# A hybrid encoder layer on eight cores: all TensorE products of the attention phase as 128 by 128 tiles

### What does the change do?

Every product of the attention phase is given 128 rows and 128 columns of weights, but for the four with the streams' states. Operands of 64 rows (trT, Sbf, s0b) get 64 rows of zeros. rot becomes a row of 256 columns of which 192 are written; a product takes the 128 columns from the wanted part on, and what lands on rows 64 to 127 is not read. The mask row becomes 128 rows, 127 of them zero. PT grows to 608 columns: a stream's exponentials are written 32 columns further for each stream, so that a window of 128 columns has them at the stream's own rows. Products for a stream then write all 128 rows, of which 32 are read. The streams' own keys are scored for all 128 keys, and a bias of -30000 (smask) makes the other streams' exponentials zero. The four AT products of the stream step become one. Further, the gains G are loaded three times instead of six and read with a repeated access, tri is kept as bf16 and loaded by POOL, and POOL fills rot, trT, Sbf, s0b and PT with zeros; TensorE, ACT and POOL wait once for these fills (pads_set). No item of the written order moves.

```diff
-    trT = sb(st, "trT", [64, 3, 2, 128], BF16)
+    trT = sb(st, "trT", [128, 3, 2, 128], BF16)
...
-    PT = sb(st, "PT", [128, 4, 512], BF16)
+    PT = sb(st, "PT", [128, 4, 608], BF16)
...
+    def rotated(u, j):
+        return rot[:, u % 4, 64 * j:64 * j + 128]
...
-            for j in range(6):
-                e.dma_start(out=G[:, j, :], in_=bc_rows((g_q if j < 2 else g_k).tensor, 0, 64)).then_inc(consts_in, 16)
+            for j in range(3):
+                e.dma_start(out=G[:, j, :], in_=bc_rows((g_k if j else g_q).tensor, 0, 64)).then_inc(consts_in, 16)
...
-                    mm = e.transpose(out=pT[0:64, (3 + j) * 128:(4 + j) * 128], in_=rot[:, u % 4, j, :], identity=ident[:, :])
+                    mm = e.transpose(out=pT[:, (3 + j) * 128:(4 + j) * 128], in_=rotated(u, j), identity=ident[:, :])
...
-                            e.matmul(pM, lhsT=rot[:, (u - 1) % 4, 1, :], rhs=vrp[:, (u - 1) % 4, 0, :], start=True, stop=False)
-                        e.matmul(pM, lhsT=rot[:, u % 4, 2, :], rhs=vrp[:, u % 4, 1, :], start=(t == 0), stop=True)
+                            e.matmul(pM, lhsT=rotated(u - 1, 1), rhs=vrp[:, (u - 1) % 4, 0, :], start=True, stop=False)
+                        e.matmul(pM, lhsT=rotated(u, 2), rhs=vrp[:, u % 4, 1, :], start=(t == 0), stop=True)
...
+                        e.matmul(pOR, lhsT=AT[:, v % 2, :], rhs=vrp[:, v % 4, 0, :], start=True, stop=False, skip_group_check=True)
                         for s in range(4):
                             own = slice(32 * s, 32 * s + 32)
-                            e.matmul(pOR[own, :], lhsT=AT[:, v % 2, own], rhs=vrp[:, v % 4, 0, :], start=True, stop=False,
-                                     tile_position=(0, 32 * s))
-                            mm = e.matmul(pOR[own, :], lhsT=trT[:, v % 3, 0, own], rhs=s0b[:, s, :], start=False, stop=True,
-                                          tile_position=(0, 32 * s))
+                            mm = e.matmul(pOR[own, :], lhsT=trT[:, v % 3, 0, own], rhs=s0b[:, s, :], start=False, stop=(s == 3),
+                                          skip_group_check=True, tile_position=(0, 32 * s))
...
-                        e.matmul(bank(b, 0, 256).rearrange("p (m q) -> p m q", m=2)[:, :, 0:64], lhsT=mrow[0:1, 0:128],
-                                 rhs=mrow[0:1, 128:256].rearrange("p (m q) -> p m q", m=2), start=True, stop=False, skip_group_check=True)
+                        e.matmul(bank(b, 0, 256).rearrange("p (m q) -> p m q", m=2)[:, :, 0:64], lhsT=mrow[:, 0:128],
+                                 rhs=mrow[:, 128:256].rearrange("p (m q) -> p m q", m=2), start=True, stop=False, skip_group_check=True)
...
-                        mm = e.matmul(psum[s:s + 32, b * 512:b * 512 + 64], lhsT=KT[:, h % 2, 32, s:s + 32], rhs=queries, start=True,
-                                      stop=True, tile_position=(0, s))
+                        mm = e.matmul(bank(b, 0, 64), lhsT=KT[:, h % 2, 32, :], rhs=queries, start=True, stop=True)
...
-                            if g == 0:
-                                mm = e.matmul(out, lhsT=PT[:, n % 4, c:c + 32], rhs=Vc[:, i % 2, k, 0:129],
-                                              start=(k == 0 and m == 0), stop=(i % 2 == 0 and k == 7 and m == 1), skip_group_check=True,
-                                              tile_position=(0, s))
-                            else:
-                                mm = e.matmul(out, lhsT=PT[rows, n % 4, c:c + 32], rhs=V[rows, h % 2, 32, 0:129], start=False,
-                                              stop=(m == 1), skip_group_check=True, tile_position=(s, s))
+                            mm = e.matmul(bank(ob, m * 129, (m + 1) * 129), lhsT=PT[:, n % 4, k * 64 + m * 32:k * 64 + m * 32 + 128],
+                                          rhs=Vc[:, i % 2, k, 0:129] if g == 0 else V[:, h % 2, 32, 0:129],
+                                          start=(g == 0 and k == 0 and m == 0), stop=(g == i % 2 and k == 7 * (1 - g) and m == 1),
+                                          skip_group_check=True)
...
+                    e.activation(out=PT[:, n % 4, s:s + w], in_=bank(b, 0, w), func=AF.Exp, scale=0.125,
+                                 bias=smask[:, i // 2:i // 2 + 1]).then_inc(exp_done, 1)
...
-                e.tensor_tensor(out=knb[:, u % 2, 0:n, :], in0=kn[:, 0:n, :],
-                                in1=G[:, 0:2 * n, :].rearrange("p (j c) d -> p j (c d)", c=2), op=ALU.mult).then_inc(knb_done, 1)
+                e.tensor_tensor(out=knb[:, u % 2, 0:n, :].rearrange("p j (c d) -> p j c d", c=2),
+                                in0=kn[:, 0:n, :].rearrange("p j (c d) -> p j c d", c=2),
+                                in1=bass.AP(G, 0, [[192, 128], [64, n], [0, 2], [1, 64]]), op=ALU.mult).then_inc(knb_done, 1)
...
             e.dma_start(out=mrow[:, :], in_=c_mrow).then_inc(mrow_in, 16)
+            e.dma_start(out=tri[:, :, :], in_=c_tri).then_inc(tri_in, 16)
             for k in range(0, 8, 2):
                 load_weights(0, k)
             e.memset(V[:, :, :, 128:130], 1.0)
             e.memset(Vc[:, :, :, 128:130], 1.0)
+            e.memset(rot[:, :, :], 0.0).then_inc(rot_set, 1)
+            e.memset(trT[:, :, :, :], 0.0)
+            e.memset(Sbf[:, :, :], 0.0)
+            e.memset(s0b[:, :, :], 0.0)
+            e.memset(PT[:, :, :], 0.0)
             e.memset(QT[:, :, :, :], 0.0).then_inc(pads_set, 1)
```

More of the change, by code:

```diff
@@ L453, in attention_phase @@
     epsr = sb(st, "epsr", [128, 2, NH])
-    tri = sb(st, "tri", [128, 2, 128])
+    tri = sb(st, "tri", [128, 2, 128], BF16)
     chn = sb(st, "chn", [64, 4, NH])
     ov = sb(st, "ov", [128, 1])
-    mrow = sb(st, "mrow", [1, 256], BF16)
-    G = sb(st, "G", [128, 6, 64])
+    mrow = sb(st, "mrow", [128, 256], BF16)
+    smask = sb(st, "smask", [128, 4])
+    G = sb(st, "G", [128, 3, 64])
     gsubs = sb(st, "gsubs", [128, 128])
@@ L472, in attention_phase @@
     s0h = sb(st, "s0h", [64, 4, 128])
-    s0b = sb(st, "s0b", [64, 4, 128], BF16)
+    s0b = sb(st, "s0b", [128, 4, 128], BF16)
     z = sb(st, "z", [128, 2, 960])
@@ L665, in stream_states @@
                 hold_shared(("MS", h))
-                e.matmul(pMS, lhsT=rot[:, u % 4, 1, :], rhs=vrs[:, :, :].rearrange("p s c -> p (s c)"), start=True, stop=True).then_inc(
+                e.matmul(pMS, lhsT=rotated(u, 1), rhs=vrs[:, :, :].rearrange("p s c -> p (s c)"), start=True, stop=True).then_inc(
                     x_filled, 1)
@@ L735, in tensor_engine @@
             q.wait_ge(mrow_in, 16)
+            q.wait_ge(pads_set, 1)
             for item in TENSOR:
@@ L782, in weights @@
                 q.wait_ge(pv_done, n - 3)
-                rows = slice(0, 128) if w == 512 else slice(32 * (i // 2), 32 * (i // 2) + 32)
-                e.activation(out=PT[rows, n % 4, 0:w], in_=psum[rows, b * 512:b * 512 + w], func=AF.Exp,
-                             scale=0.125).then_inc(exp_done, 1)
+                q.wait_ge(pads_set, 1)
+                s = 32 * (i // 2)
+                if kind == "P":
+                    e.activation(out=PT[:, n % 4, 0:w], in_=bank(b, 0, w), func=AF.Exp, scale=0.125).then_inc(exp_done, 1)
+                elif g == 0:
+                    e.activation(out=PT[:, n % 4, s:s + w], in_=bank(b, 0, w), func=AF.Exp, scale=0.125).then_inc(exp_done, 1)
+                else:
+                    q.wait_ge(consts_in, 16 * 15)
+                    e.activation(out=PT[:, n % 4, s:s + w], in_=bank(b, 0, w), func=AF.Exp, scale=0.125,
+                                 bias=smask[:, i // 2:i // 2 + 1]).then_inc(exp_done, 1)
             def key_scales(h, t):
@@ L894, in rotate @@
                 q.wait_ge(rt2_done, u + 1)
+                q.wait_ge(rot_set, 1)
                 if u >= 4:
@@ L898, in rotate @@
                         q.wait_ge(x_filled, SHARED["MS", (u - 4) // NOWN])
-                e.tensor_tensor(out=rot[:, u % 4, 0:n, :], in0=rt1[:, 0:n, :], in1=rt2[:, u % 2, 0:n, :], op=ALU.add).then_inc(rot_done, 1)
+                e.tensor_tensor(out=rot[:, u % 4, 0:64 * n].rearrange("p (j d) -> p j d", d=64), in0=rt1[:, 0:n, :], in1=rt2[:, u % 2, 0:n, :], op=ALU.add).then_inc(rot_done, 1)
             def gates(h, t):
@@ L923, in advance_state @@
                     q.wait_ge(Sbf_done, u)
-                    e.tensor_copy(out=S[:, :], in_=pM).then_inc(S_done, 1)
+                    e.tensor_copy(out=S[:, :], in_=pM[0:64, :]).then_inc(S_done, 1)
                 elif t < SAMP:
@@ L927, in advance_state @@
                     q.wait_ge(Sbf_done, u)
-                    e.scalar_tensor_tensor(out=S[:, :], in0=S[:, :], scalar=chn[:, 0, h:h + 1], in1=pM, op0=ALU.mult,
+                    e.scalar_tensor_tensor(out=S[:, :], in0=S[:, :], scalar=chn[:, 0, h:h + 1], in1=pM[0:64, :], op0=ALU.mult,
                                            op1=ALU.add).then_inc(S_done, 1)
@@ L931, in advance_state @@
                     q.wait_ge(ret_p_out, 16 * h)
```

(9 more changed lines are left out.)

30 lines of the change are left out of this document (14 added, 16 removed).

### What did one profiled run look like?

One profiled execution on the slowest core, in us unless ns is written; L12 is line 12 of the kernel. 1 busy time (PEld: TensorE's weight loads), 2 busy tenths in 40 slices (PEclk: granted clock), 3 DMA queues, 4 the chain that ended last, 5 costly groups with the idle time before them and its releaser, 6 DMA issues. The chain is left out here.

```text
span 2448.6 us, 60210 instructions; the slowest of 8 cores (2427.7 to 2448.6 us)
## 1 busy us (share of the span) xinstructions
PE 2214.1 (90%) x16706; PEld 1311.3 (54%) x16706; DVE 1454.0 (59%) x3998; ACT 1393.7 (57%) x3386; POOL 924.3 (38%) x1784
## 2 busy tenths in 40 slices
PE   2258999899999999999999999999879999999998
PEld 2113665566565566566666655655534555555444
DVE  4326766676765776776676676676244544444464
ACT  6524876677776777777777777777543111111164
POOL 1225455455554545555555554544200000000036
PEclk9998999999999999999999999999899999999999
DMA  8553336535535634543643542642592222232013
GB/s 264 196 126 85 83 85 106 82 67 115 95 72 91 103 78 101 96 84 88 115 81 82 107 85 68 112 90 54 66 194 60 43 40 38 31 48 30 1 45 118
DMA packets 203876, 215.77 MB, mean 88 GB/s; under 512 B 79200, under 2 KB 139872, under 8 KB 203424
## 3 DMA queue, kind: packets, MB, share of 16 engines
q0 software_dynamic: 113744, 82.13, 25.2%
q1 hardware_dynamic: 89808, 129.80, 17.7%
HBM read 248.65 MB, written 36.70 MB: 117 GB/s over the span
## 5 line engine op out<-in xcount | busy, mean ns | idle before, releaser
L616 PE MATMUL psum<-W,hT 128*128 128x512 bf16 (+1 forms) x3200 | 925.6, 380 | 70.7 <-DMA W<-w_in 36.1
L784 ACT ACTIVATE PT<-psum 128x512 bf16<-128x512 f32 (+1 forms) x1184 | 677.9, 586 | 201.2 <-PE psum L681 171.1
L708 PE MATMUL psum<-V,PT 128*128 128x129 bf16 x4352 | 430.6, 221 | 3.0 <-ACT PT L784 2.6
L681 PE MATMUL psum<-QTz,KT 128*128 128x256 bf16 x2176 | 422.3, 276 | 0.0
L708 PEld LDWEIGHTS psum<-V,PT 128*128 128x128 bf16 x4352 | 326.1, 99 | 175.8 <-issue 16.0
L616 PEld LDWEIGHTS psum<-W,hT 128*128 128x128 bf16 x3200 | 275.5, 99 | 147.4 <-issue 96.6
L1537 ACT ACTIVATE sgC<-psum 128x436 bf16<-128x436 f32 (+1 forms) x110 | 58.7, 534 | 397.0 <-PE psum L1448 397.0
L681 PEld LDWEIGHTS psum<-QTz,KT 128*128 128x128 bf16 x2176 | 182.2, 98 | 147.3 <-issue 5.4
L1598 DVE TENSOR_TENSOR x<-psum,x 128x1024 f32<-128x1024 f32 x136 | 166.4, 1224 | 89.7 <-PE psum L1462 88.4
L1071 POOL TENSOR_TENSOR rt<-z,sinT 128x192 f32<-128x192 f32 (+1 forms) x136 | 92.6, 681 | 256.8 <-ACT Eg L771 252.5
L1462 PE MATMUL psum<-Wd,actT 128*128 128x512 bf16 x748 | 181.6, 381 | 4.3 <-DVE x L1598 4.3
(11 more groups left out here) (156 smaller groups left out, 3724.9 us busy)
## 6 DMA issues: line engine op xcount, KB each, us to landing
hT<-hT_scr SPq DMA_DIRECT2D x128, 512.0 KB, 4.1
W<-w_in POOLq DMA_DIRECT2D x32, 512.0 KB, 6.4
KcT<-ckT POOLq DMA_DIRECT2D x64, 256.0 KB, 5.8
Vc<-cvp POOLq DMA_DIRECT2D x64, 256.0 KB, 7.6
xt<-x_own SPq DMA_DIRECT2D x17, 512.0 KB, 5.5
k_own<-kf SPq DMA_DIRECT2D x136, 64.0 KB, 1.6
v_own<-zy SPq DMA_DIRECT2D x136, 64.0 KB, 1.8
xtc<-x_own SPq DMA_DIRECT2D x17, 512.0 KB, 6.8
```

The source lines that it names most:

```text
L616: mm = e.matmul(bank(b, 0, w), lhsT=hT[:, u % HT_SLOTS, 1 if kind == "O" else 0, kt, :], rhs=W[:, h % 2, kt, c0:c0 + w], start=(kt == 0), ...
L681: mm = e.matmul(bank(b, k * 256, (k + 1) * 256), lhsT=KT[:, h % 2, 2 * g + k, :], rhs=queries, start=(k == 1 or g < i), stop=True, skip_gr ...
L708: mm = e.matmul(bank(ob, m * 129, (m + 1) * 129), lhsT=PT[:, n % 4, k * 256 + m * 128:k * 256 + (m + 1) * 128], rhs=V[:, h % 2, 2 * g + k, ...
L784: e.activation(out=PT[rows, n % 4, 0:w], in_=psum[rows, b * 512:b * 512 + w], func=AF.Exp, scale=0.125).then_inc(exp_done, 1)
```

### What were the times without the change?

| | |
|---|---|
| median of 3 runs | 2440.45 us (2437.93 to 2441.18) |
| the profiled execution | 2450.12 us; span of its slowest core (core 3) 2448.6 us |
| cores | 2427.7 to 2448.6 us, granted clock of TensorE 0.974 to 0.987 |
| attention phase on TensorE | from 142 to about 1765 us of the span |

### Faster or slower?

New time over old: 0.9654, so faster.

The changed kernel takes **2356.7 us** (median; 2352.9 to 2357.1) against 2440.8 of the kernel before, a ratio of 0.9654 [0.9635, 0.9673]: 84 us less. That lies inside the range forecast and 22 us above the forecast of 2335.

What follows compares the result with a forecast made beforehand. TensorE was taken to bound the attention phase, with pauses at weight-form changes. -144 + 30 (hT) + 10 (bank) + 6 (clock) - 2 (start) = -100, taken as -105 for overlap: median 2335 us, range 2298 to 2380.

Steps and rivals of the forecast that it cites:

- The main step: Attention phase, TensorE: removing 1474 weight-form changes at 0.098 us, plus pairs and fewer AT products, saves 144 us.
- The rival that it belongs to the bank T and R share: T and R items: the pause comes with their bank, not the form, and stays; only -10 us, 2430; chance 0.03.
- The wide loads: Attention-phase products: 1664 get 128 weight columns, put at 0 cost; rival: loads laid bare lose 163 us, 2498; chance 0.03.
- hT: TensorE's waits for fetched activations: 40 late fetches instead of 25, costing 30 us of the gain; bounds 0 and 61.
- Bank 4: Bank shared by T, R, MS and TM, drained by DVE: waits lengthen by 0.25 us each, 10 us, bounds 0 to 20.
- ACT has 27% to spare: Attention phase, 340 to 1650 us: ScalarE, next in line behind TensorE, busy 953 of 1310 us, so TensorE sets the pace.
- The clock: TensorE's granted clock in the attention phase: three more falls at 2 us, costing 6 us; bounds -10 to 25.
- The overlap: Attention phase: waits for hT and those for the bank partly cover each other, 5 us, moving -100 to -105.
- The start: Kernel start: added fills covered by the wait for W, fewer SP loads; sum -2 us, bounds -4 to +2.
- the output phase: The stretch behind 1765 us, which the change does not touch: stays at 684 us.
- waits take more than half: Attention phase: every fetch loses 1.06 us (61), bank 20, clock 20, so only -45 us, 2395; chance 0.14.
- All of it comes back: Attention phase: the chain behind hT contracts with TensorE, so -135 to -150 us, 2300; chance 0.12.

Runs made afterwards that it cites:

- the fetch first: Changed kernel with SP's fetch of hT for step u + 2 issued ahead of the key and value stores of step u: 2302.0 us, ratio 0.9423.
- The three kernels with moved items: Changed kernel, earlier hT fetch, one TM place: R at step start, 2344.1 and 2344.5 us; T one pair later, TM behind Y's third, 2308.0, or second, 2283.6.
- R put ahead: Changed kernel with earlier hT fetch and one TM place per step, R moved to the start of its step, ahead of O: 2344.1 and 2344.5 us.
- both edits: hT fetch ahead of the stores and one TM place per step in place of three: changed kernel 2287.0 and 2289.5 us, kernel before 2395.1 us.

### Why was the prediction right, and where it was not?

**The main step held.** 1474 changes at 0.098 us with the pairs and AT products were put at 144 us (with 7 taken off for changes at which TensorE waits anyway) and measured 149, and the 16 changes that were to stay are those that stayed. The reading that led there was that of starts on the timeline: neither the busy shares nor the waits show the pause. The rival that it belongs to the bank T and R share fell with the mask row, which uses another bank and costs 13 us by itself. The Trainium skill (TensorEngine Tiling (Array Packing), Key Properties) says that a change of tiling mode drains TensorE. The trace fits this, with 0.10 us from one form to the next, here also for plain operands of 64 rows or 64 columns without a tile position; that the pause is a drain is not shown (the last section has what the loads show).

**The wide loads cost nothing**, as forecast: 0.92 us for 16 of them, and the kernel with narrow ones was not faster. The rule that a load lasts as long as its columns (the Trainium skill, TensorE: Matmul & The Clock Gate, LDWEIGHTS) would have made the narrow ones the cheaper; the trace disagrees: the loads for products of 129 columns (L720) are recorded at 96 ns (median) with 32 columns of weights and at 98 with 128, and the products' starts keep 0.055 to 0.057 us apart with either. The sum's 1664 widened products leave out those in the place of L657, which it names (eight after the change); at a price of nothing that changes nothing.

**hT: right in kind, a little too large.** +30 us was forecast and +23 came; 29 waits and 44.5 us on the page in place of some 40 and 50 to 65. What the step did not have is the price of the wait as a whole: removing it gave 55 us, as the gates behind a late projection and part of the clock's loss go with it (on core 4 the granted clock fell to its lower level 16 times in the phase, and 11 times with the fetch first).

**Bank 4: the term that was mis-sized.** +10 us was forecast with a bound of 20; +29 came. The step took the 41 waits of nine rows that were there (on core 3; 26 of the 41 for orb, trT and mixT) and lengthened each by 0.25 us. On core 4 those nine rows went from 55 us in 43 times to 79 in 66. For the bank alone the length stayed (1.4 us before, 1.3 after) and the number went from 27 to 53: hand-overs that had come in time before now came late. The margin of every hand-over had to be set against the shorter step, as was done for hT, not that of those already late. The three kernels with moved items show that these waits hang together: with one place eased, the next item of the bank, the exponentials or the operands take most of it back, and R put ahead lost 56 us.

**The exponentials had no term.** TensorE's wait for PT went from 4.7 us in 10 times to 18.2 in 33, 13 us. "ACT has 27% to spare" was read as room. Its share rose only to 76% (79 was forecast), yet single exponentials arrive late already: a share is a mean, and TensorE goes in strict order.

**The clock** was put at +6 and stayed where it was: that line of the table moved by -3, and the granted clock fell to its lower level 15 times in the phase on core 4 before and 16 after, for 65 and 64 us together. **The overlap** of 5 us between waits for hT and for the bank can't be read from the table; the sum below takes it as missing. **The start** (W waited for 36.0 us on core 4 before, 37.0 after; z 4.7 and 3.7) and the output phase (676 us on core 4, then 674) stayed within their bounds.

So of the 24 us between -105 and -81 on core 4, the bank makes 19 and the exponentials 13; the overlap (5) and smaller waits such as those for ACT's gate and for operands (7) add to it, and hT (7), the clock (9) and the forms (5), all better than forecast, take it back down. That the time came within 22 us of the forecast is thus in part luck: 32 us of waits that the sum had too small or not at all stood against 21 us that went better. The rival "waits take more than half" was wrong in the size, but it named the bank at 20 us. "All of it comes back" fell with hT, whose wait did grow.

What stays open: with both edits the forms give 107 of the 149 us. The remaining 42 should lie in the waits for the bank, the exponentials and knb: between the two kernels with both edits these grew on core 4, by the starts, from 31 to 59, from 4 to 19 and from 10 to 15 us. No run took all three away at once, so that this share is argued and not shown.

### What carries over to other kernels?

Where products of different weight forms alternate, compare the starts on TensorE's timeline with those of a run of equal forms: the 0.10 us of each change stands in no busy share and no wait, and zero rows or unread columns that made the forms equal were free here, where they lengthened no stream. When the pacing engine gets faster by a tenth, go through every hand-over with its margin, not through the waits that already exist; here 26 of the bank's 53 late hand-overs were new, and they made all of the rise. Then move the transfer first (one line of the fetch gave 55 us here) and the shared buffer next, and expect a wait that is taken away inside one round of hand-overs to turn up in part at its neighbour.

### What was not expected of the hardware?

**A load at a change of form starts with its own product.** Where the form stays, a load of weights is recorded as starting right behind the start of the product ahead; where it changes, only with the product that it is for. The load of the AT product in the R item of the earlier trace rows, then of the changed kernel's R item above:

```profile
908.63 0.09 PEld L646 LDWEIGHTS psum<-trT 64*128 64x128 bf16 x1
```

```profile
922.89 0.10 PEld L653 LDWEIGHTS psum<-trT 128*128 128x128 bf16 x1
```

The products themselves start at 908.63 and 922.95. On core 4 of the kernel before, a load starts 4 ns ahead of its product (median) at the 1490 changes and 59 ns ahead elsewhere. So at a change a load starts some 0.15 us behind the start of the product ahead in place of 2 ns, and the pause of 0.10 us is about as long as a load (0.09 to 0.11 us). Whether the load makes the pause, or both wait for the same thing, no run here separates.

**The pause has a tail.** Two products of 64 weight columns start 0.08 us apart (902.84 and 902.92 above), two of 128 columns in a series 0.055 to 0.057. That is not the width alone: these pairs stand behind a change of form, and there the second of two 128- or 32-column products also follows late, after 0.067 us (medians on core 4 of the kernel before). Where TensorE had waited ahead of it, a 64-column pair starts 0.05 us apart (908.43 and 908.48 in the earlier trace rows). In a series the 32-column products with 129 streamed columns are as fast as the 128-column ones (0.92 us for 16, less the change).
